# A decoder layer in fp32: every second weight transfer of the MLP multiplied in plain fp32 in place of three passes

## The diff under test

The set `WHOLE` gains six "up" transfers (4, 6, 8, 10, 12, 14) and eight "down" transfers (0, 2, ..., 14). Their halves are multiplied by the fp32 activations (`h2_f`, or the new `hidt_f` for the first two of the four row blocks of a hidden block); the other halves stay in three passes. ScalarE's and VectorE's orders hold fewer splits, and the hidden activations are split into hi and lo only for the row blocks that need it.

```diff
-WHOLE = set(WEIGHTS[1:11]) | {("up", 0), ("up", 1)}
+WHOLE = set(WEIGHTS[1:11]) | {("up", 0), ("up", 1)} | {("up", _i) for _i in range(4, 16, 2)} | {("down", _i) for _i in range(0, 16, 2)}
...
+        hidt_f = at("hidt_f", [2, 4, P], HID + 4 * KB)
         hidt_hi = at("hidt_hi", [2, 4, P], HID + 4 * KB, F32R)
...
+            def row_products(n, banks, whole, hi, lo, first, last, columns=range(2)):
+
+                if unit_of(n) in WHOLE:
+                    wait_raw(pe, unit_of(n))
+                    for bank, j in zip(banks, columns):
+                        mm = pe.matmul(bank, whole, raw_half(n)[:, cols(j, HALF)], start=first, stop=last)
+                    return mm
+                wait_half(n)
+                return passes(banks, hi, lo, [hi_half(n)[:, cols(j, HALF)] for j in columns], [lo_half(n)[:, cols(j, HALF)] for j in columns],
+                              first, last)
...
-                    wait_half(n)
-                    mm = passes(banks, h2_hi[:, k, :], h2_lo[:, k, :], [hi_half(n)[:, cols(j, HALF)] for j in range(2)],
-                                [lo_half(n)[:, cols(j, HALF)] for j in range(2)], k == 0, k == KT - 1)
+                    mm = row_products(n, banks, h2_f[:, k, :], h2_hi[:, k, :], h2_lo[:, k, :], k == 0, k == KT - 1)
...
-                    wait_half(n)
-                    mm = passes([ps[:, i, :] for i in DOWN_BANKS], hidt_hi[:, b % 2, j, :], hidt_lo[:, b % 2, j, :],
-                                [hi_half(n)[:, cols(i, HALF)] for i in range(2)], [lo_half(n)[:, cols(i, HALF)] for i in range(2)],
-                                b == 0 and j == 0, False)
+                    mm = row_products(n, [ps[:, i, :] for i in DOWN_BANKS], hidt_f[:, b % 2, j, :], hidt_hi[:, b % 2, j, :],
+                                      hidt_lo[:, b % 2, j, :], b == 0 and j == 0, False)
...
-                        if i == 0:
-                            wait_half(n)
-                        mm = passes([ps[:, DOWN_BANKS[i], :]], hidt_hi[:, b % 2, j, :], hidt_lo[:, b % 2, j, :],
-                                    [hi_half(n)[:, cols(i, HALF)]], [lo_half(n)[:, cols(i, HALF)]], False, j == 3)
+                        mm = row_products(n, [ps[:, DOWN_BANKS[i], :]], hidt_f[:, b % 2, j, :], hidt_hi[:, b % 2, j, :],
+                                          hidt_lo[:, b % 2, j, :], False, j == 3, (i,))
...
-                act.activation(hidt_hi[:, b % 2, :, :].rearrange("p a b -> p (a b)"), ps[:, HIDT_BANKS[b % 2], :], ACT.Copy).then_inc(s_hthi, 1)
-
-            next_hi(7)
+                act.activation(hidt_f[:, b % 2, 0:2, :].rearrange("p a b -> p (a b)"), ps[:, HIDT_BANKS[b % 2], 0:2 * P], ACT.Copy)
+                act.activation(hidt_hi[:, b % 2, 2:4, :].rearrange("p a b -> p (a b)"), ps[:, HIDT_BANKS[b % 2], 2 * P:4 * P],
+                               ACT.Copy).then_inc(s_hthi, 1)
+
+            next_hi(6)
             relu(0)
             relu(1)
-            next_hi(3)
+            next_hi(1)
             hidden_hi(0)
...
-                dve.tensor_tensor(hidt_lo[:, b % 2, :, :].rearrange("p a b -> p (a b)"), ps[:, HIDT_BANKS[b % 2], :],
-                                  hidt_hi[:, b % 2, :, :].rearrange("p a b -> p (a b)").bitcast(F32), ALU.subtract).then_inc(s_htlo, 1)
+                dve.tensor_tensor(hidt_lo[:, b % 2, 2:4, :].rearrange("p a b -> p (a b)"), ps[:, HIDT_BANKS[b % 2], 2 * P:4 * P],
+                                  hidt_hi[:, b % 2, 2:4, :].rearrange("p a b -> p (a b)").bitcast(F32), ALU.subtract).then_inc(s_htlo, 1)
...
```

More of the change, by code:

```diff
@@ L1130, in hidden_hi @@
                     act.wait_ge(s_used, down_done(b - 2))
-                act.activation(hidt_hi[:, b % 2, :, :].rearrange("p a b -> p (a b)"), ps[:, HIDT_BANKS[b % 2], :], ACT.Copy).then_inc(s_hthi, 1)
-            next_hi(7)
+                act.activation(hidt_f[:, b % 2, 0:2, :].rearrange("p a b -> p (a b)"), ps[:, HIDT_BANKS[b % 2], 0:2 * P], ACT.Copy)
+                act.activation(hidt_hi[:, b % 2, 2:4, :].rearrange("p a b -> p (a b)"), ps[:, HIDT_BANKS[b % 2], 2 * P:4 * P],
+                               ACT.Copy).then_inc(s_hthi, 1)
+            next_hi(6)
             relu(0)
             relu(1)
-            next_hi(3)
+            next_hi(1)
             hidden_hi(0)
+            next_hi(1)
+            hidden_hi(1)
             next_hi(2)
-            hidden_hi(1)
-            next_hi(4)
             relu(2)
             relu(3)
+            next_hi(2)
+            hidden_hi(2)
+            next_hi(2)
+            hidden_hi(3)
             next_hi(4)
[L1144 to L1147, removed]
             relu(4)
             relu(5)
-            next_hi(5)
+            next_hi(2)
             hidden_hi(4)
+            next_hi(2)
+            hidden_hi(5)
             next_hi(4)
-            hidden_hi(5)
-            next_hi(7)
             relu(6)
             relu(7)
-            next_hi(5)
+            next_hi(2)
             hidden_hi(6)
-            next_hi(4)
+            next_hi(2)
             hidden_hi(7)
-            next_hi(2)
         @block.vector
@@ L1456, in hidden_lo @@
                 dve.wait_ge(s_hthi, b + 1)
-                dve.tensor_tensor(hidt_lo[:, b % 2, :, :].rearrange("p a b -> p (a b)"), ps[:, HIDT_BANKS[b % 2], :],
-                                  hidt_hi[:, b % 2, :, :].rearrange("p a b -> p (a b)").bitcast(F32), ALU.subtract).then_inc(s_htlo, 1)
-            next_lo(7)
+                dve.tensor_tensor(hidt_lo[:, b % 2, 2:4, :].rearrange("p a b -> p (a b)"), ps[:, HIDT_BANKS[b % 2], 2 * P:4 * P],
+                                  hidt_hi[:, b % 2, 2:4, :].rearrange("p a b -> p (a b)").bitcast(F32), ALU.subtract).then_inc(s_htlo, 1)
+            next_lo(6)
             square_hidden(0)
             square_hidden(1)
-            next_lo(3)
+            next_lo(1)
             hidden_lo(0)
+            next_lo(1)
+            hidden_lo(1)
             next_lo(2)
-            hidden_lo(1)
-            next_lo(4)
             square_hidden(2)
             square_hidden(3)
+            next_lo(2)
+            hidden_lo(2)
+            next_lo(2)
+            hidden_lo(3)
             next_lo(4)
[L1471 to L1474, removed]
             square_hidden(4)
             square_hidden(5)
-            next_lo(5)
+            next_lo(2)
             hidden_lo(4)
+            next_lo(2)
+            hidden_lo(5)
             next_lo(4)
-            hidden_lo(5)
-            next_lo(7)
             square_hidden(6)
             square_hidden(7)
-            next_lo(5)
+            next_lo(2)
             hidden_lo(6)
-            next_lo(4)
+            next_lo(2)
             hidden_lo(7)
-            next_lo(2)
             dve.wait_ge(s_gatec, 2)
```

## What the kernel has to compute

```python
def hybrid_layer(x, c_act, ...):
    ada = (c_act @ w_ada + b_ada)[:, None, :]
    shift1, scale1, gate1, shift2, scale2, gate2 = jnp.split(ada, 6, axis=-1)
    h = rms_norm(x, norm1_g) * (1.0 + scale1) + shift1
    proj = h @ w_in
    ...
    mixed = jnp.concatenate([attn.astype(x.dtype), ret.astype(x.dtype)], axis=-1) @ w_out
    x = x + gate1 * mixed
    h = rms_norm(x, norm2_g) * (1.0 + scale2) + shift2
    x = x + gate2 * (jnp.square(jax.nn.relu(h @ w_mlp1)) @ w_mlp2)   # w_mlp1 (1024, 4096), w_mlp2 (4096, 1024)
    return x
```

## The kernel as it stood

| | |
|---|---|
| median of 2 runs | 298.4 us |
| the profiled execution, its own time | 300.8 us |
| its span on the slowest core (all cores 291.8 to 299.2) | 299.2 us |
| TensorE matmul busy | 270.6 us (90%) |
| VectorE busy | 201.2 us (67%) |
| ScalarE busy | 156.4 us (52%) |
| DMA | 81.00 MB, mean 271 GB/s |
| share of the chain that ended last | TensorE 70%, DMA 9%, ScalarE 7%, VectorE 6% |

### Profiler output for the unedited kernel

The page is one execution under the profiler, slowest core; times in us unless marked ns, Lnnn a source line. Parts: engine busy times, 40 slices in busy tenths (PEclk is TensorE's granted clock), DMA queues, the critical chain, the costliest instruction groups (busy, mean ns, idle before and its releaser), DMA issues.

```text
span 299.2 us, 4016 instructions; the slowest of 8 cores (291.8 to 299.2 us)
## 1 busy us (share of the span) xinstructions
PE 270.6 (90%) x1266; PEld 196.7 (66%) x1266; DVE 201.2 (67%) x235; ACT 156.4 (52%) x253; POOL 4.2 (1%) x9
## 2 busy tenths in 40 slices
PE   0266999989999999999999899959999999999994
PEld 0023776668768568468688664434888888888883
DVE  0745163358479885885879812431999999899883
ACT  2326253474646229629570003245989578678650
POOL 1020000200000000000000000000000000000000
PEclk9999999999999999999999999968999999999999
DMA  5999999997389999699499999999999999999401
GB/s 133 325 283 306 308 269 300 322 335 247 101 231 290 319 313 286 195 266 314 111 230 267 212 306 350 331 335 329 342 346 318 322 328 339 332 324 332 157 2 72
DMA packets 29484, 81.00 MB, mean 271 GB/s; under 512 B 1872, under 2 KB 11288, under 8 KB 28440
## 3 DMA queue, kind: packets, MB, share of 16 engines
q1 hardware_dynamic: 28832, 79.24, 85.2%
q10 hardware_dynamic: 392, 0.82, 1.3%
q0 software_dynamic: 240, 0.68, 0.7%
HBM read 80.22 MB, written 0.52 MB: 270 GB/s over the span
## 4 chain that ended last, share of the span: by engine, by line
PE 70%; DMA 9%; ACT 7%; DVE 6%; issue 4%; SPq 2%; DVEq 0%; ACTq 0%
PE ps L468 15%; PE ps L470 15%; PE ps L472 15%; PE ps L538 7%; DMA raw<-in_w_ada 5%; PE ps L723 5%; DMA raw<-in_w_out 4%; PE ps L821 3%; ACT ht_f L949 2%; PE ps L556 2%; PE ps L525 1%; PE ps L841 1%; ACT wkv_hi L911 1%; PE ps L787 1%; SPq L402 1%
## 5 line engine op out<-in xcount | busy, mean ns | idle before, releaser
L1176 DVE TENSOR_TENSOR lo<-raw,hi 128x1024 fp32r<-128x1024 f32 x62 | 71.7, 1218 | 3.1 <-ACT hi L907 3.1
L907 ACT ACTIVATE hi<-raw 128x1024 fp32r<-128x1024 f32 x62 | 60.4, 1055 | 6.7 <-DMA raw<-in_w_mlp 6.7
L468 PE MATMUL ps<-wkv_hi,ht_hi 128*128 128x512 f32 x128 | 44.1, 426 | 2.9 <-DVE ht_lo L1220 2.9
L470 PE MATMUL ps<-wkv_lo,ht_hi 128*128 128x512 f32 x128 | 40.5, 398 | 0.0
L472 PE MATMUL ps<-wkv_hi,ht_lo 128*128 128x512 f32 x128 | 40.0, 394 | 0.0
L468 PEld LDWEIGHTS ps<-wkv_hi,ht_hi 128*128 128x128 f32 x128 | 22.7, 193 | 11.8 <-issue 8.7
L470 PEld LDWEIGHTS ps<-wkv_lo,ht_hi 128*128 128x128 f32 x128 | 24.6, 192 | 5.6
L472 PEld LDWEIGHTS ps<-wkv_hi,ht_lo 128*128 128x128 f32 x128 | 24.4, 191 | 5.5
L1214 DVE TENSOR_TENSOR wkv_lo<-wkv_f,wkv_hi 128x1024 fp32r<-128x1024 f32 x8 | 9.8, 1226 | 20.3 <-ACT wkv_hi L911 20.3
L538 PE MATMUL ps<-raw,own_f 128*128 128x512 f32 x48 | 21.5, 594 | 0.0
L468 PE MATMUL ps<-hi,hidt_hi 128*128 128x512 f32 x64 | 20.8, 395 | 0.0
(11 more groups left out here) (174 smaller groups left out, 372.5 us busy)
## 6 DMA issues: line engine op xcount, KB each, us to landing
raw<-in_w_mlp SPq DMA_DIRECT2D x32, 1024.0 KB, 20.3
raw<-in_w_ada SPq DMA_DIRECT2D x32, 512.0 KB, 10.5
raw<-in_w_ada SPq DMA_DIRECT2D x8, 1024.0 KB, 11.8
raw<-in_w_in SPq DMA_DIRECT2D x7, 1024.0 KB, 9.9
wkv_f<-in_w_in SPq DMA_DIRECT2D x8, 512.0 KB, 12.2
stg<-x_later SPq DMA_DIRECT2D x5, 512.0 KB, 8.3
raw<-in_w_out SPq DMA_DIRECT2D x4, 512.0 KB, 11.0
raw<-in_w_out SPq DMA_DIRECT2D x2, 1024.0 KB, 16.5
```

Source lines behind the costliest of these rows:

```text
L468: pe.matmul(b, thi, w, start=first, stop=False)
L470: pe.matmul(b, thi, w, start=False, stop=False)
L907: act.activation(hi_half(n), raw_half(n), ACT.Copy).then_inc(s_whi, 1)
L1176: dve.tensor_tensor(lo_half(n), raw_half(n), hi_half(n).bitcast(F32), ALU.subtract).then_inc(s_wlo, 1)
```

## Measured

Change in run time: +3.1%.

| | before | after |
|---|---|---|
| median, us | 299.73 (10 runs, 298.19 to 302.31) | 308.63 (11 runs, 307.23 to 310.57) |
| ratio | | 1.0308, 95% interval 1.0267 to 1.0348 |
| the profiled execution, its own time | 300.8 us | 308.39 us |
| its span on the slowest core | 299.2 us | 306.8 us |
| TensorE matmul busy | 270.6 us | 279.4 us |

The account below looks back on a forecast made before the run. The prediction took TensorE to bound the MLP: 298.4 us plus 9.2 us for 28 halves in plain fp32, nothing for removed copies, about 307.6 us. It predicted 307.4 us, range 304.0 to 310.5, with 0.88 for slower by over 2%.

Parts of the forecast that it names:

- TensorE is the limit: In the MLP: TensorE busy 10.00 of 10 us at full clock, with the chain of waits running through it without a gap.
- the copies are worth nothing: MLP splits: removing 28 halves' copies, some 30 us on ScalarE and 34 us on VectorE, was given nothing.
- the main term: MLP products on TensorE: 1.72 us a half in plain fp32 against 1.39 in passes, 9.2 us for 28 halves.
- mixing the forms costs nothing: Steps from plain fp32 products to passes on TensorE: no gap in the trace, so no cost expected.
- no new wait arises: MLP: the copies still made on ScalarE and VectorE need landed data; no new wait expected.
- a longer lead of the loads: MLP weight loads: slower products leave them a longer lead over TensorE; no size given.
- The way to the other side: MLP: 192 remaining passes fall from 0.232 to 0.215 us, saving 3.4 us, ending at 304.2; chance of within 2% 0.11.

## Afterwards

### Why the prediction was right, and where a step was off

The prediction was 307.4 us, 304.0 to 310.5, slower by over 2%; measured were 308.63 us against 299.73, a ratio of 1.0308 (1.0267 to 1.0348).

**The main cause** is the form of the product on the engine that sets the end. A half of a transfer (128 rows, 1024 columns) in plain fp32 takes TensorE 3.43 / 2 = 1.715 us; in three passes it takes 1.37 us. With 28 halves changed over, the MLP from its first to its last pass grew from 85.5 to 95.5 us, by 10.0 us and to within 0.2 us alike on every core. The Trainium skill states in "FP8 and Floating Point Precision", section "TensorE Precision Notes", that true fp32 is four passes through the array, high and low parts multiplied each with each. This trace is in accord with that: a plain product of 512 columns takes 0.858 us, more than three of the fp32r passes seen here (0.228 us each, 0.68 us) and a little less than four (0.91 us).

**That TensorE is the limit, and the copies are worth nothing.** This held, and it was shown from both sides. With plain products and all the copies put back in the order of before, the stretch was 95.5 us, as without them. With three passes and the copies of the 28 halves left out (in the order of before, with other data of the same shape in place of these weights), it was 85.5 us on every core at full clock, as with them. About 32 us of VectorE and 27 us of ScalarE went away and bought no time.

**The size of the main term.** For each half the prediction set 1.72 us in plain fp32 against 1.39 us in passes, 9.2 us for all 28; the stretch grew by 10.0. Its 1.39 us was read from the first half behind plain products, and that is not the usual one. Further on in the kernel before, a pair of passes takes 0.45 us (start, length, what):

```profile
212.43 0.45 PE ps L468 x2
212.88 0.45 PE ps L470 x2
213.34 0.45 PE ps L472 x2
213.79 0.45 PE ps L468 x2
```

That is 1.36 us a half. Added up over the chain of waits of the whole MLP, the passes of the 60 halves of before take 82.0 us, 1.367 us each, and the plain products after take 48.0 us, 1.716 us a half. So the term is 28 x (1.716 - 1.367) = 9.8 us.

**That mixing the forms costs nothing.** Almost: there is no gap, but passes behind other work are a little longer. In the same chain the 32 halves that stayed in passes take 44.1 us, 1.377 us each, 0.010 us more than before and 0.3 us in all. With it the sum is 10.1 us, against 10.0 measured.

**The total.** That the ratio gives 9.2 us for the whole kernel, the very sum of the prediction, is in part luck. The interval reaches from 8.0 to 10.4 us and cannot tell 9.2 from 10.0, and the stretch alone, which differs by 0.2 us at most between cores, shows the main term to be too small. The forecast also started from 298.4 us, where more runs of the kernel before gave 299.73.

**That no new wait arises.** It did not in this kernel, where no wait of TensorE shows in the MLP. The reason that the prediction gave was a longer lead of the loads behind slower products, and the trace fits it: in the changed kernel the hi copies of the MLP waited for loads 2.6 us at most on any core, while with three passes in the same order, and the same copies left out, they waited 13.5 us or more on every core. What the prediction did not see is that the change also put the hidden activations behind copies of later transfers. In that kernel with three passes six of eight cores lost 0.6 to 4.5 us near the end, and it took 301.77 us against 299.60 (1.0067, 1.0028 to 1.0107); with the order of before put back into it, the cores at full clock were at 85.5 us again. The order has a price, which the slower products hide.

**The way to the other side.** The prediction named disturbance of the passes by the two vector engines, and 3.4 us back if it went with their work (192 passes at a gain of 0.017 us are 3.3 us). It fell: with the copies of 28 halves left out, a pair of passes took 0.45 us, as with them. Near the end of the kernel before there is also a stretch in which neither vector engine does anything (busy us and instructions of PE, PEld, DVE, ACT, POOL; then PEclk, DMA share, GB/s):

```profile
291.20:292.60 1.40, 1.40 (x8) 1.16 (x7) 0.00 (x0) 0.00 (x0) 0.00 (x0) 1.00 0.04 12
```

The chain of waits has five passes there from 291.37 to 292.50 us, 0.226 us each, as elsewhere. The Trainium skill's "TensorE: Matmul & The Clock Gate", section "Wait — 56ns, not 53.3ns?", gives 215.7 ns for a warm matmul of 512 columns. A quarter of a plain product, 0.214 us, is close to that, and an fp32r pass, at 0.228 us here, is 0.012 us longer; what makes it longer was not tried and stays open.

### What to carry to other kernels

Where one engine is busy for the whole stretch at full clock, price a change by what it does to that engine, per unit of work, and give nothing for relief elsewhere: here a quarter more time for each product outweighed 58 us of copies that disappeared. Take the unit's price from a long run of it, since the first piece behind another kind of work can be 2% off (1.39 us for a half against 1.37). And an order of work that is harmless behind a slow consumer can make it wait once the consumer is faster, so test the order by itself before the next change.

### What the runs showed of the hardware that was not expected

On one core of the kernel with three passes and the new order, TensorE stood idle for 2.7 us in the middle of dense work, and this cost more than itself. Behind it the granted clock was 0.66 over 5 us, a pair of passes took 0.85 us in place of 0.45, and the stretch of the MLP on that core was 4.5 us longer. It does not follow every such wait: on two other cores, idle for 2.1 and 2.0 us at the same place, the clock stayed at 1.00 and the stretch was 2.4 and 2.3 us longer. What decides between the two was not tried.
